# Gathers one block further ahead of the result writes, and w2 loaded in 8 KB runs, in a mixture-of-experts layer

## The edit

In GpSimd's program the gather of block b+3 is issued ahead of the write of block b; before, the gather of block b+2 was issued ahead of the write of block b, that is, right behind the write of block b-1. Partition p of a w2 buffer now holds rows 2p and 2p+1 of each half of w2, side by side, where it held row p of each quarter; the transposes of the hidden activations take every second column, so that they match.

```diff
             def load2(e, b):
                 src = a["moe_w2"][0]
                 src = src[e:e + 1] if isinstance(e, int) else src[bass.ds(e, 1)]
-                sp.dma_start(w2s(b % 2), src.rearrange("e (k p) n -> p (e k) n", p=P)).then_inc(sem("w2_in"), 16)
+                sp.dma_start(w2s(b % 2).rearrange("p (m f) d -> p m (f d)", m=2),
+                             src.rearrange("e (m p f) n -> p (e m) (f n)", m=2, f=2)).then_inc(sem("w2_in"), 16)
...
             gather(1)
             hold(sem("hg_tr"), 2)
             gather(2)
+            hold(sem("hg_tr"), 3)
+            gather(3)
             scatter(0)
-            with pool.Fori(1, nblk - 2) as b:
-                hold(sem("hg_tr"), b + 2)
-                gather(b + 2)
+            with pool.Fori(1, nblk - 3) as b:
+                hold(sem("hg_tr"), b + 3)
+                gather(b + 3)
                 scatter(b)
+            scatter(nblk - 3)
             scatter(nblk - 2)
             scatter(nblk - 1)
             hold(sem("y_sc"), 16 * nblk)
...
             def turn_hid(b, half):
                 pe.wait_ge(sem("hid"), b + 1)
                 for k in range(2 if half else 4):
-                    ins = tr(bank(4, P, k * P), hid[:, k * P:(k + 1) * P], ident)
+                    m, f = divmod(k, 2)
+                    ins = tr(bank(4, P, k * P), hid[:, 256 * m:256 * m + 256].rearrange("p (q f) -> p f q", f=2)[:, f, :], ident)
                 ins.then_inc(sem("hid_t"), 1)
```

## The program it belongs to

```python
# h: 512 tokens x 1024; 32 experts, two chosen for each token
gates = jnp.sum(jax.nn.one_hot(eid, MOE_EXPERTS) * w[..., None], axis=1)
out = jnp.zeros(h.shape, jnp.float32)
for e in range(MOE_EXPERTS):
    hid = jax.nn.silu(h @ w1[e]) * (h @ w3[e])      # 1024 -> 512
    out = out + gates[:, e:e + 1] * (hid @ w2[e])   # 512 -> 1024
```

## Where the time went without the edit

| | |
|---|---|
| median of 3 runs | 1240.85 us (1234.61 to 1242.91) |
| profiled execution | 1241.04 us, span 1239.2 us |
| granted TensorE clock, mean | 0.882 |
| TensorE busy | 978.0 us, 79% of the span |
| VectorE / ScalarE / GpSimd busy | 429.1 / 248.4 / 150.2 us |
| DMA queue of the weights (q1) | 246.04 MB, 52.2% of the span of 16 engines |
| DMA queue of gathers and writes (q0) | 18.27 MB, 5.7% |
| both, bytes over the span | mean 214 GB/s |

### One profiled run, no edit

One profiled execution on the slowest core, in us unless ns is written; L12 is line 12 of the kernel. 1 busy time (PEld: TensorE's weight loads), 2 busy tenths in 40 slices (PEclk: granted clock), 3 DMA queues, 4 the chain that ended last, 5 costly groups with the idle time before them and its releaser, 6 DMA issues.

```text
span 1239.2 us, 11806 instructions
## 1 busy us (share of the span) xinstructions
PE 978.0 (79%) x3837; PEld 471.6 (38%) x3837; DVE 429.1 (35%) x1093; ACT 248.4 (20%) x527; POOL 150.2 (12%) x385
## 2 busy tenths in 40 slices
PE   4789998877999889974978787878787867676780
PEld 2355554644454443462433333333233323232320
DVE  3356747645767651352112111212111111111115
ACT  4311002033445541110101010101010101010102
POOL 3110100110000000000011111111212121211112
PEclk9999999878889999965989898889888887878795
DMA  9841211230514800043897888787888887878735
GB/s 315 319 119 60 35 68 68 39 102 1 214 58 179 196 1 17 34 153 145 337 361 304 343 310 326 295 344 301 316 327 314 322 334 286 339 289 344 290 138 208
DMA packets 60916, 264.84 MB, mean 214 GB/s; under 512 B 11208, under 2 KB 13568, under 8 KB 41936
## 3 DMA queue, kind: packets, MB, share of 16 engines
q1 hardware_dynamic: 48256, 246.04, 52.2%
q0 software_dynamic: 12448, 18.27, 5.7%
q10 hardware_dynamic: 176, 0.05, 0.0%
HBM read 266.18 MB, written 22.26 MB: 233 GB/s over the span
## 4 chain that ended last, share of the span: by engine, by line
issue 43%; PE 35%; DVE 7%; POOL 5%; DMA 5%; ACT 3%; POOLq 1%; SPq 0%; ACTq 0%; DVEq 0%
PE PS L705 10%; PE PS L938 4%; PE PS L840 3%; DMA BIG<-in_w_mod 3%; POOL S5R L562 2%; POOL held L553 2%; PE PS L615 2%; PE PS L863 2%; PE PS L664 2%; DMA S5R<-xh_d,gidx 1%; PE PS L851 1%; PE PS L1010 1%; DVE sml L1718 1%; PE PS L868 1%; PE PS L773 1%
## 5 line engine op out<-in xcount | busy, mean ns | idle before, releaser
L1007 PE MATMUL PS<-BIG,S5R 128*64 128x512 f32 x768 | 170.1, 595 | 0.8 <-ACT S5R L1281 0.8
L992 PE MATMUL PS<-CST,S5R 128*128 128x128 f32 x248 | 53.0, 383 | 143.2 <-DMA S5R<-xh_d,gidx 143.2
L705 PE MATMUL PS<-BIG 128*128 128x512 f32 (+2 forms) x352 | 142.8, 564 | 3.2 <-DVE BIG L1445 3.2
L1027 PE MATMUL PS<-BIG,S5R 128*64 128x512 f32 x384 | 111.7, 735 | 1.2 <-DVE S5R L2015 1.2
L992 PEld LDWEIGHTS PS<-CST,S5R 128*128 128x128 f32 x248 | 43.8, 212 | 167.1 <-DMA S5R<-xh_d,gidx 163.7
L1997 DVE TENSOR_SCALAR S5R<-PS,fcp 128x128 f32<-128x128 f32 x124 | 42.3, 403 | 168.5 <-PE PS L992 168.5
L1010 PE MATMUL PS<-BIG,S5R 128*128 128x512 f32 x224 | 99.0, 601 | 1.6 <-ACT S5R L1281 1.6
L705 PEld LDWEIGHTS PS<-BIG 128*128 128x128 f32 x352 | 66.4, 197 | 70.6 <-issue 67.0
L1007 PEld LDWEIGHTS PS<-BIG,S5R 128*64 128x64 f32 x768 | 53.2, 137 | 100.7 <-issue 99.8
L1281 ACT ACTIVATE S5R<-PS,fcp 128x128 f32<-128x128 f32 x124 | 46.8, 458 | 196.3 <-PE PS L992 196.3
L553 POOL TENSOR_TENSOR held<-held 1x1 f32<-1x1 f32 x147 | 26.9, 183 | 468.0 <-DVE S5R L2015 249.9
(11 more groups left out here) (424 smaller groups left out, 1099.3 us busy)
## 6 DMA issues: line engine op xcount, KB each, us to landing
BIG<-in_moe_w SPq DMA_DIRECT2D x124, 1024.0 KB, 9.2
BIG<-in_moe_w SPq DMA_DIRECT2D x31, 2048.0 KB, 8.8
BIG<-in_w_mod SPq DMA_DIRECT2D x12, 2048.0 KB, 9.0
BIG<-in_w_in SPq DMA_DIRECT2D x3, 2048.0 KB, 12.4
QKV<-in_x SPq DMA_DIRECT2D x8, 512.0 KB, 13.9
BIG<-in_w_out SPq DMA_DIRECT2D x2, 2048.0 KB, 13.5
BIG<-pair_d SPq DMA_DIRECT2D x8, 512.0 KB, 6.4
S5R<-k_d POOLq DMA_DIRECT2D x16, 128.0 KB, 5.8
```

The costliest lines, as they stand in the source:

```text
L705: ins = mm(dst[:, c0:width], hT[:, k, tok], wslot(n, width)[:, k, c0:width], start=(k == 0), stop=(k == KD - 1))
L992: ins = tr(bank(k // 4, P, (k % 4) * P), hg.rearrange("p (q k) -> p k q", k=KD)[:, k, :], ident)
L1007: ins = mm(PS[r, 1024:1536].rearrange("p (m h) -> p m h", m=2), hgT[:, k, 0:64], w13(side)[:, :, k, 256 * m:256 * m + 256], start=(k == 0) ...
L1027: ins = mm(PS[64 * n:64 * n + 64, 2560:3072], hidT[:, k % 2, 64 * (k // 2):64 * (k // 2) + 64], w2s(side)[:, k, 512 * n:512 * (n + 1)], st ...
```

## A guess before measuring

The prediction took weight transfers as the limit: 437 us of DMA busy time at 95% gives 460 us of a 530 us stretch, 70 us less, about 75 over all blocks. So 1240.85 - 75 = 1166 us, range 1140 to 1208.

## Measured

The edit saved 8.8% of the run time.

The changed kernel takes 1130.66 us (median of 4 runs, 1124.62 to 1133.02) against 1239.49 us before: a ratio of 0.9117, 95% interval 0.9066 to 0.9168. It is 109 us faster.

The account below looks back on a forecast made before the run.

Parts of the forecast that it names:

- the gathers, issued ahead of the writes: In the expert loop's half blocks, nearly all of TensorE's 120.7 us of waiting for gathered rows can go.
- the transfers of weights would then be the limit: In the expert loop, faster blocks make the weights the limit; their floor gives back 93 us at most.
- 95% busy engines: In a 530 us stretch of the expert loop, 437 us of DMA busy time becomes 460 us, hence 70 us gained.
- scaling from its stretch to all blocks: In the expert loop, 70 us gained in the 530 us stretch becomes about 75 us over all blocks.
- just as `up` ends: In one half block, an early gather could go out near 800.5 and land near 810, as `up` ends.
- The w2 runs: In the w2 loads, half the number of packets, worth a few microseconds at best, within the range.
- The turning with a stride of two: In TensorE's turning, the stride of two costs nothing visible; turning the rows already reads with a stride of eight.
- The strongest way to the other side: Gathers land later by as much as they start earlier and delay writes; 31 blocks each lose half a microsecond: 1256 us.

## Review

### Why the prediction was wrong in its size

The prediction had the way and the mechanism right, and forecast 1166 us (1140 to 1208) where 1130.66 us were measured.

**The main cause: the gathers, issued ahead of the writes, no longer hold up TensorE, and with that the weight transfers run without a break.** TensorE's wait for gathered rows fell from 143.2 us to 12.6 us over the run. With the new order of gathers alone the kernel took 1135.24 us, and that wait was 11.8 us; with the old order, and w2 loaded in 8 KB runs with the strided turning that belongs to them, it took 1252.07 us, 0.8% slower than before, and the wait was 150.6 us. This step of the prediction held.

**That the transfers of weights would then be the limit** held too. With half of the w2 bytes left out the changed kernel took 1075.24 us, 55 to 59 us less; with half of the matmuls of the w2 product left out, 66 us of TensorE's busy time, it took 1125.58 us, 5 to 9 us less (the first figure between the medians, the second by the ratios to the kernel before). The profile of the changed kernel would lead one to blame TensorE, 99.99 us busy from 700 to 800 us. The Trainium skill, Perfetto Trace Analysis, "Identifying the Most-Contended Engine", says that matmul busy time is no good measure of how near TensorE is to its limit. By that rule the row says little, and the run with half of the product bears it out.

**The step that failed is the size of the floor: "95% busy engines".** The prediction took the time in which the DMA engines were busy before, 437 us of a stretch of 530, as what the weights need, and filled them to 95%, for 75 us over all blocks. Even full engines would by that busy time have given back only some 106 us of the loop, and 107.8 came. Over the whole loop of 592.3 us the sum runs so:

- The engines were busy for 82.0% of it, 486 us; at 95% that is 512 us and a gain of 80 us. The prediction's scaling from its stretch to all blocks gave 75, 5 us too few.
- The engines were in fact busy for 98.0% of the loop. 486 / 0.98 = 496 us: 16 us more.
- The same bytes took 475 us of the engines (98.0% of 484.5), not 486: 11 us more. The new order alone had 98.3% of 487.9 us, 480 us; the 8 KB runs alone 79.1% of 603.1 us, 477 us. So 5 to 9 of the 11 us go with the larger packets, and the rest with the new order.

75 + 5 + 16 + 11 = 107 us, against 107.8 us by which the loop became shorter. The 16 and the 11 rest on single profiles and on a share that reads up to 1.02 in a stretch, so the split between them is rough. The busy time of engines that were often idle was taken as a floor, and an allowance of 5% put on top; both were on the careful side. Why the queue fills so well was not tested, but the waits fit: before, SyncE, which issues the weight loads, waited 447 us of the loop for TensorE to free buffers, and only 1.5 us for a load; after, 42.5 us for TensorE and 286 us for loads. With TensorE ahead, two sets of buffers left a load outstanding nearly all the time. The Trainium skill, DMA: Bandwidth & Descriptors, "Bandwidth", has 425 GB/s for a load of 16 MB that GpSimd issues, with the other core of the pair idle. The trace, of loads of 1 and 2 MB from SyncE, comes near it in the first stretch of the loop: 419 GB/s from 600 to 700 us. From 900 to 1000 us it ran at 386 GB/s with the engines at 99%; why the rate drifts down was not tried.

**One row was misread, without harm to the sum.** The prediction took 799.49 us as the start of `down`, and so of the free rows buffer. That was the edge of the stretch that its timeline showed, which cut a group of 16 matmuls in two. Shown from 783 us on, the trace of the kernel before has

```profile
793.27 1.97 PE L992 MATMUL PS<-CST,S5R 128*128 128x128 f32 x8 [5.91 <-DMA S5R<-xh_d,gidx]
795.04 8.05 PE L1032 MATMUL PS<-BIG,S5R 128*128 128x512 f32 x16
```

The buffer was free at about 795 us, so an early gather had some 4 us more in hand than the prediction's "just as `up` ends". The changed kernel shows the same margin: in the block from 743 us on the gather went out at 745.74, at the median of 8.7 us it would land near 754.4, and its rows were turned at 758.61. This fits with how little wait was left.

**The w2 runs, "a few microseconds at best"**, held: under the new order 4.6 us between the medians with and without them, 2 us by the ratios to the kernel before, with overlapping intervals. **The turning with a stride of two**, which the prediction put at nothing, has a small price on TensorE: 16.5 us of busy time against 14.7 us for the 76 matmuls that turn the product without the stride, 1.8 us over the run. **The strongest way to the other side**, gathers that land later by as much as they start earlier, did not come: the median gather took 8.7 us to land under full queues, 8.2 us before. In exchange it went out 1.2 us after the rows buffer was free, in the block from 743 us, and before the change 12.2 us after it, in the block from 793 us.

### What to carry to other kernels

When a wait on a side engine falls away and loads become the limit, read from the issuing queue's waits whether a load will always be outstanding. If so, put the engines at 98% or more, as here, and take the busy time that they had when often idle as an upper bound: here it was 11 us of 486 too long. In a loop with one buffer, issue the refill when the buffer comes free, not behind an unrelated wait of the same engine. An engine that reads as full is tested by taking work from it; and a start time from a timeline is read well inside the stretch shown.

### What the runs showed of the hardware

The landing of the gathers went with the length of the w2 runs more than with the load on the queues. Rows of the DMA issues in the loop (median us to landing), for the kernel before, the new order alone, the 8 KB runs alone, and the changed kernel:

```profile
S5R<-xh_d,gidx POOLq DMA_INDIRECT x29, 8.2
```

```profile
S5R<-xh_d,gidx POOLq DMA_INDIRECT x29, 8.1
```

```profile
S5R<-xh_d,gidx POOLq DMA_INDIRECT x29, 8.7
```

```profile
S5R<-xh_d,gidx POOLq DMA_INDIRECT x29, 8.7
```

With 4 KB runs it is 8.2 and 8.1 us, with 8 KB runs 8.7 us in both; the changed kernel with half of the w2 loads left out had 8.4 us, and with half of the w2 product left out 8.5 us. The result writes went with the load as well: 7.2 us in the kernel before, 7.8 us with the 8 KB runs alone, 8.1 and 8.2 us in the two with the new order. The Trainium skill, DMA: Bandwidth & Descriptors, "Queues, rings and completion order", says that a DMA engine which has work for several queues changes over at packet boundaries only. By that rule a gather would wait longer behind larger packets; the four rows fit it, but no run singled it out. It may be a reason why the 8 KB runs alone were 0.8% slower: there the gathers were on the path.

Turning the gathered rows became cheaper once TensorE did not stop before it: 383 ns for one matmul before, 289 ns after, at a granted clock of 0.90 and 1.00 from 700 to 800 us (1.00 is the upper of its two levels, 2.4 GHz; 0.90 is a mean over stretches at both). TensorE's busy time over the run fell from 978.0 to 944.4 us. Not all of its work went that way: one matmul of `up` in the half blocks went from 595 to 629 ns, and there TensorE now waits for weights.

The operand that TensorE loads ahead of a turning matmul took longer to load with a stride of two. These rows are the weight loads of the turning of the product (busy us, mean ns of one, idle time before), in the kernel before and in the changed one:

```profile
L1016 PEld LDWEIGHTS PS<-CST,S5R 128*128 128x128 f32 x76 | 8.3, 140 | 23.1 <-issue 22.4 <-DVE S5R L2005 0.7
```

```profile
L1023 PEld LDWEIGHTS PS<-CST,S5R 128*128 128x128 f32 x76 | 12.0, 205 | 22.7 <-issue 22.0 <-DVE S5R L2012 0.7
```

It is 140 ns with the new order alone as well, and 205 ns with the 8 KB runs and the strided turning alone, so it does not go with the order; and of the two other edits only the stride touches this operand.
